# Mixer of a hybrid encoder block: the light units of the input projection in another order, one K tile in both column halves each

**Trace summary.** How to read it: one execution, slowest core, us unless ns; L and a number is a source line. 1 busy time by engine, 2 the same in 40 slices (tenths; PEclk the granted TensorE clock), 3 DMA queues, 4 the chain that set the end, 5 groups by cost and what they waited for, 6 DMA issues and landing times.

```text
span 704.7 us, 6937 instructions; the slowest of 8 cores (696.9 to 704.7 us)
## 1 busy us (share of the span) xinstructions
PE 582.1 (83%) x2980; PEld 282.2 (40%) x2980; DVE 176.2 (25%) x272; ACT 98.6 (14%) x149; POOL 3.6 (1%) x11
## 2 busy tenths in 40 slices
PE   8989999999999998999986566566666666668866
PEld 7755764667667775433321111111111111113322
DVE  6866954225555211410000000000000000001201
ACT  6722041110451201200000000000000000001101
POOL 0100000000000000000000000000000000000000
PEclk9989999999999999999999999999999999999999
DMA  8998399987999999999999999999999999999993
GB/s 239 334 328 291 108 302 337 336 261 224 311 345 321 334 342 315 343 320 344 340 343 341 332 346 343 342 343 333 341 346 341 326 344 342 346 342 326 342 343 136
DMA packets 45694, 223.33 MB, mean 317 GB/s; under 512 B 5208, under 2 KB 5464, under 8 KB 30304
## 3 DMA queue, kind: packets, MB, share of 16 engines
q1 hardware_dynamic: 45664, 222.90, 94.5%
HBM read 222.36 MB, written 0.52 MB: 316 GB/s over the span
## 4 chain that ended last, share of the span: by engine, by line
DMA 53%; PE 42%; SPq 2%; DVE 1%; ACT 1%; issue 0%; DVEq 0%; ACTq 0%
DMA raw_x<-pairs 14%; DMA raw<-pairs 14%; DMA raw_w<-pairs 9%; PE psA L554 6%; PE psB L735 6%; PE psA L555 5%; PE psA L556 5%; DMA raw_k<-pairs 5%; DMA raw_p<-pairs 5%; DMA scratch<-pairs 5%; PE psA L735 4%; DMA raw<-stream 2%; PE psB L655 2%; PE psA L631 2%; PE psB L664 2%; PE psB L727 2%
## 5 line engine op out<-in xcount | busy, mean ns | idle before, releaser
L1550 DVE SCALAR_TENSOR_TENSOR qt<-psA,rowp 128x512 f32<-128x512 f32 x8 | 5.5, 691 | 295.0 <-PE psA L750 295.0
L554 PE MATMUL psA<-xx,wh 128*128 128x512 f32 x120 | 49.6, 414 | 0.0
L555 PE MATMUL psA<-xx,wh 128*128 128x512 f32 x120 | 48.3, 402 | 0.0
L556 PE MATMUL psA<-xx,wl 128*128 128x512 f32 x120 | 48.1, 401 | 0.0
L735 PE MATMUL psB<-raw,qt 128*64 128x512 f32 x144 | 34.8, 602 | 13.5 <-DMA raw<-pairs 13.5
L1181 ACT ACTIVATE hs<-psA 128x512 f32<-128x512 f32 x8 | 4.8, 597 | 287.7 <-PE psA L735 287.7
L735 PE MATMUL psA<-raw,zf 128*64 128x512 f32 x112 | 26.9, 601 | 11.9 <-DMA raw<-pairs 11.9
L735 PE MATMUL psB<-raw_x,qt 128*64 128x512 f32 x84 | 21.5, 632 | 11.2 <-DMA raw_x<-pairs 11.1
L554 PEld LDWEIGHTS psA<-xx,wh 128*128 128x128 f32 x120 | 23.1, 193 | 13.0 <-issue 7.8
L554 PE MATMUL psA<-ph,wh 128*128 128x512 f32 x64 | 26.0, 406 | 0.0
L556 PEld LDWEIGHTS psA<-xx,wl 128*128 128x128 f32 x120 | 23.1, 192 | 5.6
(11 more groups left out here) (344 smaller groups left out, 777.8 us busy)
## 6 DMA issues: line engine op xcount, KB each, us to landing
raw<-stream SPq DMA_DIRECT2D x65, 512.0 KB, 13.3
raw<-pairs SPq DMA_DIRECT2D x30, 1024.0 KB, 33.1
raw_x<-pairs SPq DMA_DIRECT2D x18, 1024.0 KB, 33.5
raw_x<-stream SPq DMA_DIRECT2D x27, 512.0 KB, 12.3
raw_g<-pairs SPq DMA_DIRECT2D x12, 1024.0 KB, 32.9
raw_p<-pairs SPq DMA_DIRECT2D x12, 1024.0 KB, 32.6
raw_w<-pairs SPq DMA_DIRECT2D x12, 1024.0 KB, 33.4
raw_k<-pairs SPq DMA_DIRECT2D x12, 1024.0 KB, 33.2
```

Source lines behind the costliest of these rows:

```text
L554: pe.matmul(out, a[0], b[0], start=first, stop=False)
L555: pe.matmul(out, a[0], b[1], start=False, stop=False)
L556: return pe.matmul(out, a[1], b[0], start=False, stop=last)
L1550: link(dve.scalar_tensor_tensor(out=r, in0=hidden_tile(c), scalar=0.0, in1=over_tiles(rowp[:, 1, :], NH), op0=ALU.max, op1=ALU.mult))
```

**Old kernel.**

| what | value |
|---|---|
| median of 3 runs | 724.82 us |
| the profiled execution, its own time | 706.62 us |
| span of its slowest core (core 6) | 704.7 us |
| spans of the 8 cores | 696.9 to 704.7 us |
| TensorE matmul busy | 582.1 us, 83% |
| VectorE busy, ScalarE busy | 176.2 us, 98.6 us |
| moved by DMA | 223.33 MB, mean 317 GB/s |
| chain that ended last, by engine | DMA 53%, PE 42% |

**Task.**

```python
xn = rms_norm(h, g_mix_pre)
q, k, v, o, gi, gf, u = split(xn @ w_in)              # 1024 columns each, gates 8 + 8
q, k = silu(causal_depthwise_conv([q, k], w_qk_conv)) # 4 taps
cell = mlstm_chunkwise(q, k, v, log_i, log_f)         # 8 heads x 128, chunks of 64
h_ml = sigmoid(o) * rms_norm(cell, g_mlstm)
h_pool = multiscale_pool(u, w_pool, pool_scale)       # windows 2, 4, 8, 16; 256 channels each
h = x + rms_norm([h_ml, h_pool] @ w_out, g_mix_post)
h = h + rms_norm(square(relu(rms_norm(h, g_ff_pre) @ w_ff1)) @ w_ff2, g_ff_post)
gate = sigmoid(rms_norm(h, g_ple_gate) @ w_ple_gate)
out = h + rms_norm((p @ w_ple_proj) * gate, g_ple_post)
```

**Change tried.** The o, q, u and v weights come as units of one K tile in both column halves (before: two K tiles in one half), so that each projection is one run of 16 units into one PSUM bank and has one own turn (before: two of each). The own turns become transposes. The light units come as o, u, q (before: o0, o1, q0, q1, u0, u1); 25 of them stand among k0's units (before 8) and 23 among k1's (before 32, and the 8 of u1 behind k1). Pooling follows k1's sixth unit. Fourteen `outp` units stand ahead of the first `x` unit and two behind the last `v` unit (before: ten ahead, six between the `x` units). The tiles hT, emb, cf and mixp lie over other memory. All four window sums come before the o rows on VectorE, and the gates are spread over the partitions after k0's seventh unit (before: after k1's first).

The order of the units, the slots and the tiles:

```diff
 
-OWN_BANK = {"o0": 3, "o1": 3, "q0": 2, "q1": 1, "u0": 0, "p0": 0, "u1": 3, "p1": 3}
-HALO_BANK = {"q0": 0, "q1": 3}
-SCORE_BANK = 2
-K0_OWN = {3: [("o0", 0), ("o0", 1)], 4: [("o0", 2), ("o0", 3)], 5: [("o0", 4), ("o0", 5)], 6: [("o0", 6), ("o0", 7)]}
-OWN_STEPS = {"o1": (0, (4, 4)), "q0": (2, (4, 4)), "q1": (4, (4, 4)), "u0": (6, (4, 4))}
-OUTP_FIRST, OUTP_MID = (0, 1, 2, 3), (8, 9, 10, 11, 4, 5)
-OUTP_LAST = dict(zip(range(2, 8), (6, 7, 12, 13, 14, 15)))
-
-
-def own_units(step):
-
-    out = []
-    for name, (first, counts) in OWN_STEPS.items():
-        if first <= step < first + len(counts):
-            at = sum(counts[:step - first])
-            out += [(name, at + j) for j in range(counts[step - first])]
-    return out
+OWN = ("o", "u", "q", "p")
+OWN_BANK = {"o": 3, "q": 1, "u": 3, "p": 0}
+HALO_BANK = 2
+SCORE_BANKS = (1, 2)
+DEN_BANK = 1
+MIX_BANKS = (3, 0)
+GATE_BANKS = (1, 2)
+LIGHT = {("k0", 2): ("o", 3), ("k0", 3): ("o", 4), ("k0", 4): ("o", 5), ("k0", 5): ("o", 4), ("k0", 6): ("u", 3), ("k0", 7): ("u", 6),
+         ("k1", 0): ("u", 7), ("k1", 1): ("q", 4), ("k1", 2): ("q", 4), ("k1", 3): ("q", 4), ("k1", 4): ("q", 4)}
+
+
+def light_units(step):
+
+    name, count = LIGHT.get(step, ("", 0))
+    first = sum(n for at, (other, n) in LIGHT.items() if other == name and at < step)
+    return [(name, first + i) for i in range(count)]
 
 
 UNIT_ORDER = []
 for _i in range(8):
-    UNIT_ORDER += [("k0", _i)] + K0_OWN.get(_i, [])
+    UNIT_ORDER += [("k0", _i)] + light_units(("k0", _i))
 for _i in range(8):
-    UNIT_ORDER += [("k1", _i)] + own_units(_i)
-UNIT_ORDER += [("u1", _j) for _j in range(4)] + [("pool", 0)]
-UNIT_ORDER += [("u1", _j) for _j in range(4, 8)] + [("outp", _j) for _j in OUTP_FIRST] + [("pool", 1)]
-UNIT_ORDER += [("outp", _j) for _j in OUTP_MID]
+    UNIT_ORDER += [("k1", _i)] + light_units(("k1", _i))
+    if _i == 5:
+        UNIT_ORDER += [("pool", 0), ("pool", 1)]
+UNIT_ORDER += [("outp", _j) for _j in range(14)]
 for _i in range(8):
-    if _i in OUTP_LAST:
-        UNIT_ORDER += [("outp", OUTP_LAST[_i])]
-    UNIT_ORDER += [("x", _i)] + ([("v0", _i - 1), ("v1", _i - 1)] if _i else [])
-UNIT_ORDER += [("v0", 7), ("v1", 7)]
+    UNIT_ORDER += [("x", _i)] + ([("v", 2 * _i - 2), ("v", 2 * _i - 1)] if _i else [])
+UNIT_ORDER += [("v", 14), ("v", 15), ("outp", 14), ("outp", 15)]
...
-PARTS_FIRST = (1, 2, 2, 3, 4, 4, 5, 5)
-PARTS_LAST = (1, 2, 3, 4, 4, 5, 5, 5)
+PARTS_FIRST = (1, 2, 2, 3, 3, 4, 4, 4)
+PARTS_LAST = (1, 2, 3, 3, 3, 4, 4, 4)
...
-SHORT = {"e": UNIT["k1", 5], "l": UNIT["outh", 3], "h": UNIT["outh", 3], "o": UNIT["outh", 15], "b": UNIT["outh", 15],
-         "f": UNIT["k1", 1], "a": UNIT["k1", 0], "d": UNIT["k0", 7], "s": UNIT["outp", 1],
-         "z": UNIT["x", 0] - 1}
+SHORT = {"e": UNIT["k1", 7], "l": UNIT["outh", 3], "h": UNIT["outh", 3], "o": UNIT["outh", 15], "b": UNIT["outh", 15],
+         "f": UNIT["k1", 0], "a": UNIT["k0", 7], "d": UNIT["k0", 7], "s": UNIT["k1", 6], "z": UNIT["x", 0] - 1}
...
-FREE = {"raw": 0, "e": UNIT["k0", 3], "g": UNIT["u1", 7] + 1, "k": UNIT["outp", OUTP_MID[0]],
-        "n": UNIT["x", 1], "x": XX_END, "l": UNIT["k1", 0] + 1, "p": UNIT["x", 7] + 1, "y": UNIT["v1", 7] + 1, "m": UNIT["pool", 1], "c": UNIT["x", 1] + 1,
-        "h": XX_END, "o": UNIT["q1", 7] + 1, "b": XX_END, "t": 0, "r": UNIT["k1", 7] + 3, "f": UNIT["k0", 3], "a": UNIT["o0", 1] + 1, "d": UNIT["k0", 3]}
+FREE = {"raw": 0, "e": UNIT["k0", 3], "g": UNIT["u", 15] + 1, "k": UNIT["x", 0],
+        "n": UNIT["x", 1], "x": XX_END, "l": UNIT["u", 3], "p": UNIT["x", 7] + 1, "y": UNIT["v", 15] + 1, "m": UNIT["outp", 13],
+        "c": UNIT["x", 1] + 1, "h": UNIT["k1", 3] + 1, "o": UNIT["q", 15] + 1, "b": UNIT["k1", 4] + 1, "t": 0, "r": UNIT["outp", 4],
+        "f": UNIT["k0", 3], "a": UNIT["k0", 3] + 1, "d": UNIT["k0", 3]}
...
-XX_FIRST = {"x": 0, "s": SLOTS["x"], "z": SLOTS["x"] + SLOTS["s"]}
+XX_FIRST = {"x": 0, "s": SLOTS["x"] + 3, "z": SLOTS["x"] + 3 + SLOTS["s"]}
...
+        hT = sb("hT", [P, KT, T])
+        emb = sb("emb", [P, KT, T])
+        cf = sb("cf", [P, H, T])
+        mixp = sb("mixp", [P, H, T])
...
-        hT = sb("hT", [P, KT, T])
-        emb = sb("emb", [P, KT, T])
-        cf = sb("cf", [P, H, T])
-        mixp = sb("mixp", [P, H, T])
```

The new units and turns on TensorE (the old ones are in the kernel above; `wide_unit` and `turn` are the functions used there):

```diff
+            def v_unit(j):
+
+                u = UNIT["v", j]
+                pe.wait_ge(yt_v if j % 2 else yt_a, j // 2 + 1)
                 pe.wait_ge(*raw_in_of(u))
-                for k, kt in enumerate(kts):
-                    mm = pe.matmul(out[T * k:T * (k + 1), :], x[:, kt, :], raw_of(u)[:, S * k:S * (k + 1)],
-                                   start=first, stop=last)
+                for i in range(NT):
+                    for half in range(2):
+                        a = T * (2 * i + half)
+                        o = S * half + P * i
...
+            def o_unit(j):
+
+                pe.wait_ge(xo_ready, j // 2 + 1)
+                wide_unit(UNIT["o", j], bank(OWN_BANK["o"]), xo[:, j, 0:T], j == 0, j == KT - 1)
+
+            def q_unit(j):
...
+            def u_unit(j):
+
+                u = UNIT["u", j]
+                out = bank(OWN_BANK["u"])
+                if j == 0:
+                    pe.wait_ge(own_read, 1)
+                    pe.wait_ge(xg_ready, 1)
+                pe.wait_ge(*raw_in_of(u))
+                for i in range(2):
+                    for half in range(2):
+                        mm = pe.matmul(out[T * half:T * (half + 1), 256 * i:256 * (i + 1)], xg[:, 2 * half + i, j, :],
+                                       raw_of(u)[:, S * half + 256 * i:S * half + 256 * (i + 1)],
+                                       start=j == 0 and i == 0, stop=j == KT - 1 and i == 1)
+                mm.then_inc(unit_done, 1)
...
+            def own_turn(name):
+
+                pe.wait_ge(ts_ready, OWN.index(name) + 1)
+                if name == "q":
+                    pe.wait_ge(ts2_ready, 1)
+                    for i in range(NT):
+                        c = 2 * (CONV - 1)
+                        pe.matmul(psB[:, S * HALO_BANK + c * i:S * HALO_BANK + c * (i + 1)], ts2[:, P * i:P * (i + 1)],
+                                  sel[:, :, :].rearrange("p b c -> p (b c)"), start=True, stop=True)
+                turn(bank(OWN_BANK[name]), ts, own_mm)
...
+            def pool_unit(b):
+
+                u = UNIT["pool", b]
+                out = bank(OWN_BANK["p"])
+                pe.wait_ge(*raw_in_of(u))
+                pe.wait_ge(pool_f, 1)
+                for i in range(2):
+                    n = 2 * b + i
+                    for k in range(2):
+                        for half in range(2):
+                            o = S * i + 256 * k + P * half
+                            mm = pe.matmul(out[T * half:T * (half + 1), P * n:P * (n + 1)], pp[:, 2 * n + k, :],
+                                           raw_of(u)[:, o:o + P], start=n == 0 and k == 0, stop=n == NT - 1 and k == 1)
+                mm.then_inc(unit_done, 1)
```

The order on TensorE:

```diff
             for i in range(8):
                 window_unit("k0", i)
                 if i == 3:
                     gate_columns()
-                if i == 5:
-
-                    pe.wait_ge(gate_sb, 1)
-                    pe.wait_ge(row_ready, 2)
-                    pe.matmul(psB[0:H, S:2 * S], gsel[:, 0, :], gsb[:, :], start=True, stop=True)
-                    pe.matmul(psB[0:H, 0:S], gsel[:, 1, :], gsb[:, :], start=True, stop=True).then_inc(gate_f, 1)
-                for name, j in K0_OWN.get(i, ()):
-                    own_unit(name, j)
-                if i == 3:
-                    stat()
-            own_turn("o0")
+                if i == 4:
+                    gate_sums()
+                if i == 6:
+                    own_turn("o")
+                for name, j in light_units(("k0", i)):
+                    light_unit(name, j)
+                    if (name, j) == ("o", 4):
+                        stat()
+                if i == 6:
+                    gate_spread()
 
             for i in range(8):
                 window_unit("k1", i)
-                if i == 0:
-
-                    pe.wait_ge(gate_rows, 1)
-                    for t in range(TT):
-                        pe.transpose(psB[:, 2 * S + H * t:2 * S + H * (t + 1)], ga[:, P * t:P * (t + 1)], ident[0:H, 0:H])
-                    for h in range(H):
-                        mm = pe.matmul(psB[:, P * h:P * (h + 1)], nsel[:, h, :], gpair[:, :], start=True, stop=True)
-                    mm.then_inc(gate_cols, 1)
-                elif i == 2:
-                    own_turn("o1")
-                elif i == 4:
-                    own_turn("q0")
-                elif i == 6:
-                    own_turn("q1")
-                if i >= 6:
-                    scores(0, i - 6)
-                for name, j in own_units(i):
-                    own_unit(name, j)
-
-            own_unit("u1", 0)
-            own_unit("u1", 1)
-            own_turn("u0")
-            own_unit("u1", 2)
```

(205 more changed lines are left out.)

237 lines of the change are left out of this document (80 added, 157 removed).

**Estimate beforehand.** The prediction took the end to be set by the bytes and the DMA time lost while TensorE's units hold slots. It summed 7 us back from the slots and up to 3 more to 716 us, range 698 to 731 us.

**Outcome.** Run time went up by 2.0%.

The changed kernel took 727.86 us (median of 4 executions, 726.62 to 728.5), the kernel before 719.87 us (median of 4). The ratio is 1.0198 with a 95% interval of 1.0175 to 1.0221, a slowdown on the face of it; whether it is over 2% the interval leaves open. This ratio can't be read without knowing that in each of the four executions of the changed kernel two neighbouring cores had a mean TensorE clock near 0.95 and ended 10 to 16 us behind the mean of the other six, while the two fastest executions of the kernel before (713.23 and 714.92 us) were, by their times, free of that.

What follows compares the result with a forecast made beforehand.

Steps and rivals of the forecast that it cites:

- up to 3 more: Added to the 7 us from the slots: up to 3 us more where the clock or the earlier turns help.
- The gap of 60 to 100 us closes: Mixer: light units set early free slots faster than DMA fills them, so this gap in DMA work should largely close.
- A gap stays or grows behind k1's last light units, and one may open among the x units: k1's last three units have almost no light units beside them; another gap may open at 200 to 260 us.
- Some 7 us come back: By k1's end some 10 more units through, 15 us more DMA work possible, some 8 us later: returns about 7 us.
- Its frame: From 330.35 us on transfers follow one another; the end is set by bytes and DMA time lost before, 20.6 us.
- New waits take about 8 us: Waits for q's rows and k's last convolutions, with only 13 outp units to hide VectorE work: about 8 us, an estimate.
- 16 instead of 22 light units among the x units may cost: Among the x units: with fewer light units there, another DMA gap may open at 200 to 260 us.
- Four own turns fewer: On TensorE: the four own turns saved give it about 4 us.

**Why the prediction was wrong.**

The prediction was 716 us, 1.2% faster than 724.82 us, by about 9 us given back: 7 us from slots that come free earlier, and up to 3 more. Measured were 727.86 us and a ratio of 1.0198, so the change went the other way. That 727.86 us lies within the forecast's 698 to 731 us is owed to the spread of the runs of before, for which that range had been made wide, and not to the reasoning. In what follows an undisturbed core is one whose mean granted TensorE clock was above 0.965, and a pair is two neighbouring cores under it.

**The main cause of the measured 2% is the clock of one pair of cores.** In the four executions of the changed kernel that were compared, two cores of eight had a mean clock of 0.94 to 0.95; in the profiled one cores 2 and 3 were granted 0.81 from about 60 to 215 us, all through the part of the kernel where TensorE is the limit, and took 722.3 and 726.5 us where the other six took 708.1 to 712.3 us. The multiplications by v behind the last `x` unit started 13 us later on core 3 than on core 0, and from there both needed 447 to 449 us. Repeated unchanged on another chip, the changed kernel took 709.0 to 710.0 us without such a pair and 721.8 us with one (medians 709.7 and 721.8 us), so a pair is worth 12 us; the kernel before took 707.6 us there without one, 0.3% less. The two differences, 12.0 and 2.2 us, make up the measured 2%, some 14 us. The prediction put nothing for it in its sum: the trace of before had a stretch of 0.81 too, on cores 2 and 3 from about 275 to 435 us, where DMA sets the pace and it cost nothing. The 724.82 us that it started from were, by their size, probably such an execution themselves, as the two fastest took 713.23 and 714.92 us; no clocks were kept of them.

**The change's own cost is 3.5 us on undisturbed cores (705.7 against 702.2 us), from a wait that it uncovered.** In the changed kernel heads 4 to 7 of k are ready some 14 us behind k's last heavy unit (11.3 us of light units and 2.9 us of waiting); VectorE scales and convolves them in that time. Before, 20.9 us of light units and their turns covered it; the change had spent the u and pooling units earlier and left 11.3 us. TensorE waited 2.9 us, and behind the wait, from 194 to 204 us, it was granted 0.52 of its full clock, which is its lower level of 1.2 GHz for nearly all of that time: 32 score matmuls took 7.09 instead of 3.79 us. The Trainium skill, "TensorE: Matmul & The Clock Gate", section "What's actually happening", says that an idle TensorE falls to 1.2 GHz and that activity brings 2.4 GHz back. The trace agrees, with 7.09 against 3.79 us behind the wait. With twelve small matmuls put into the wait the clock stayed at 1.00 and the undisturbed cores took 701.2 us instead of 705.7 us. With three of the four taps of k's convolution left out for heads 4 to 7, some 9 us less of VectorE work, the wait was gone and they were 4.3 us under the kernel before (702.1 against 706.4 us on one chip), and the same edit in the kernel before changed nothing (0.9982).

Point by point:

- *The gap of 60 to 100 us closes.* Right: on core 3 of one chip, undisturbed, the DMA share was 1.00 and 0.88 in the two halves of that stretch, and 0.59 and 0.89 in the kernel before with the three taps left out (which ran as the kernel before does); 2.4 us were lost instead of 10.4 us.
- *A gap stays or grows behind k1's last light units, and one may open among the x units.* Right: 0.77 and 0.86 from 160 to 200 us and 0.63 from 240 to 260 us, against 0.90, 0.98 and 1.00.
- *Some 7 us come back.* This is the step that failed. Its frame held: behind 280 us the DMA share is 1.00 in both kernels, so the end follows what DMA has moved by then. But it took the closed gap off the loss and put nothing for the new gaps that it named itself. A load that starts early only fills a slot earlier; DMA then ran into the next shortage of slots. In the same two traces 18.8 us of DMA time were lost in the stretches with gaps instead of 16.6 us, and 83.2 MB instead of 84.6 MB were moved by 280 us; so nothing came back, and that core ended 3.9 us later (706.5 against 702.6 us). In nine traces of these two kernels and their variants the end lay 440 to 449 us behind the last x unit on 71 of 72 cores, whatever the gaps before it were.
- *New waits take about 8 us.* The size was about right (3.6 + 2.9 + 2.3 = 8.8 us of waits on an undisturbed core, against one of 1.2 us and one of 2.0 us on two cores of the kernel before), but the sum that gave the forecast left them out, and it had no term for the lower clock behind the wait for k. That was more than half of what this wait cost: 4.5 us came back when only the clock was held up, out of some 8 us (3.5 + 4.3, an estimate across the two chips) with the wait gone. The other two waits (3.6 and 2.3 us) were not taken away in any run.
- *16 instead of 22 light units among the x units may cost.* Not borne out: with six outp units put back among the x units the undisturbed cores took 8.6 us more than in the kernel before (715.0 against 706.4 us on one chip), with them ahead 3.5 us more (on the other), since the units put back no longer covered VectorE's work and the wait for k grew from 2.9 to 8.1 us.
- *Four own turns fewer (the steps that bring a finished tile from tokens to channels) give TensorE 4 us.* Consistent with the 4.3 us by which the changed kernel without the wait for k is under the kernel before, but not measured by itself.

What stays open is whether the changed order calls the pair into being. A pair that ended more than 8 us late was there in 13 of 16 executions of the changed kernel and in 30 of 40 of it and its variants together, and in 21 of 63 of the kernel before and its variant; on one chip in 9 of 12 against 7 of 24. The count is one-sided, so the pair may in part belong to the change; no run isolated a reason.

**What to carry to other kernels.**

When weights stream through a ring of slots, look for the last stretch in which DMA waits for a slot, and for the engine that frees it: here the time won at an earlier gap was lost again there, and the end lay 440 to 449 us behind one point of TensorE's work on 71 of 72 cores. Before light units are moved away from a place, count what they cover there on the other engines (here work of VectorE's that took some 14 us), and fill a wait that stays with small matmuls, as the lower clock behind it can cost more than the wait (here 4.5 against 2.9 us). On eight cores, compare the granted clock of every core before believing a ratio; two cores at a lower grant made 12 us here, more than three times what the change's own wait did.

**What the hardware showed that I had not expected.**

The grant of 0.81 came to neighbouring pairs of cores (2 and 3, 0 and 1, 4 and 5, 6 and 7), each by itself, and lasted some 150 us in most traces. It lies between TensorE's levels of 1.2 and 2.4 GHz. In the traces of the changed kernel and its variants it mostly began near 60 us, in two pairs near 40 us, and in both traces of the kernel before that show it near 275 us. With the twelve small matmuls in the wait one pair (4 and 5) had it from before 20 to over 500 us and took 731.2 and 733.7 us, and its neighbours 6 and 7 had it from about 350 us to the end and took only 700.6 and 703.4 us: what it costs depends on whether TensorE or DMA sets the pace there. The Trainium skill, "TensorE: Matmul & The Clock Gate", section "Seeing it yourself", gives a grant of 13/16, 0.8125, once three cores of a die run dense matmuls, for the whole die. The level agrees with the trace's 0.81, the extent doesn't: cores 0 and 1, of the same die, had 0.984 and 0.976 in mean while cores 2 and 3 had 0.946 and 0.944. The same section of the Trainium skill says that all-zero operands don't trip it. Here only one operand was zero: with zeros as the moving operand of the heavy matmuls of k and x, 10 of 11 executions had such a pair, while their stationary operands and the light units of o, q, u and pooling were what they were; no run had all operands zero.
